# A norm's last tile and its square become operands of the column sums

## The chip, the cores and the metric

The kernel runs on one core of one Trainium2 chip. The metric is the device time of one execution in microseconds (us). On one core five engines run side by side and wait for each other over semaphores: TensorE (PE, with its weight loads as PEld), VectorE (DVE), ScalarE (ACT), GpSimd (POOL) and SyncE (SP), which issues the DMAs.

## The reference

Two layers of a diffusion block over 256 latent and 256 context tokens of width 1024 (feed-forward, a gated DeltaNet beside a convolution module, attention), then two layers of a hybrid attention block and a last RMS norm. What matters here are its norms:

```
def layer_norm(x, g, b):
    xf = x.astype(jnp.float32)
    mu = xf.mean(-1, keepdims=True)
    var = jnp.square(xf - mu).mean(-1, keepdims=True)
    return ((xf - mu) * lax.rsqrt(var + LN_EPS) * g + b).astype(x.dtype)
...
def rmsnorm(x, g):
    xf = x.astype(jnp.float32)
    y = xf * lax.rsqrt(jnp.mean(xf * xf, axis=-1, keepdims=True) + RMS_EPS)
    return (y * g.astype(jnp.float32)).astype(x.dtype)
```

Each needs, for every token, the sum over the 1024 channels of the squares, and a layer norm the sum of the values too.

## The kernel before

Activations lie with channels on the partitions and tokens along the rows: x is eight tiles of 128 channels by n tokens (`Xt[0]` to `Xt[7]`, `KD` = 8), where n is 512 while both token sets are carried (`T`) and 256 for the latent tokens alone (`L`). A sum over channels is therefore one over the eight tiles and then over the 128 partitions.

One Python generator, `order()`, yields the steps of the whole program in one order; each engine's program takes from it the steps that it knows and runs them in that order. No engine passes over a step that waits, so what stands behind a waiting instruction on its engine waits too. PSUM banks and scratch tiles come from small rotations (`Rot`): `get` hands out a buffer with the steps that must be over, `give` returns it. The two buffers for squares are `sqs`.

A norm's sums are built by the class `Sums`. `add` is called for each tile as it becomes ready: ACT squares it into a buffer of `sqs` (`square`, L2262), and the running sums `accS` (of values) and `accQ` (of squares) grow by one tile (`acc_pool`, L2967, on POOL for tiles 0 to 6, `acc_dve`, L2519, on DVE for the last one). With `both=False` (an RMS norm) there is no sum of values; then `accQ` takes every other square on POOL and `accS` the others on DVE. `finish` lets PE sum over the partitions: `colsum` (L1972) issues for each 128 tokens one matmul whose stationary operand is the 128x128 piece of the running sum and whose moving operand is one column of ones, so that PSUM gets one column of 128 tokens. An f32 matmul of this kind stands as two records in the trace (240 records for 120 matmuls). For a layer norm, `finish` issues: two fill matmuls (L1949, work on the modulation that is put here so that PE has something to do), the column sum of `accS`, one fill, the column sum of `accQ`, the spread of the mean over the partitions (L1978), one fill, the spread of the inverse deviation (L1978), four fills. Between them DVE works out mean and variance (L2526 to L2537) and ACT the square root (L2270). `Norm.tile` then subtracts (L2580), multiplies (L2586), modulates (L2591, L2288) and splits each tile into a high and a low half (ACT L2242, POOL L2963 or DVE) for the matmuls of the next linear layer (L1907, L1908, L1910). The high half is written over what the last fill reads, so L2242 waits for it.

There are eleven such norms: four layer norms of 512 tokens with fills (after feed-forwards 0, 1 and 2, and after the first mixer), the layer norm of four tiles in the convolution module (`conformer_norm`, 512 tokens, among the steps of the recurrent scan), a layer norm of 256 tokens with fills, one with linear matmuls in the fills' place (after feed-forward 3), and four RMS norms of 256 tokens (the memory's, the two layers' of the second block, the last one).

Of the kernel before, what the change touches and what calls it, by code (L numbers as in the profile page):

```python
# [14 lines left out]
D, T, L = 1024, 512, 256  # L15
# [218 lines left out]
def build(nc, nch, W, PRM, CST, XT, MT, OUT, stage="all"):  # L234
    ctx = ExitStack()
    with ctx:
# [27 lines left out]
        def P(name, a=0, b=None):  # L264
            t, o, w = at[name]
            return t[:, o + a:o + (w if b is None else b)]
# [69 lines left out]
        def order():  # L336
# [143 lines left out]
            def columns(n, squares):  # L480
                b, free, bi = banks.get()
                col, cfree, ci = cols_.get()
                u = new()
                yield "colsum", u, b, squares, n, free
                return u, b, bi, col, cfree, ci
# [14 lines left out]
            class Sums:  # L500
                def __init__(self, n, both=True, need=()):
                    self.n, self.both, self.count = n, both, 0
                    self.s, self.q, self.p = list(need), list(need), list(need)

                def acc(self, eng, dst, src, copy, need):
                    u = new()
# [3 lines left out]
                def add(self, ap, need, last=False):  # L510
                    sq, free, i = sqs.get()
                    sq = sq[:, 0:self.n]
                    u = new()
                    yield "square", u, sq, ap, need + free
                    eng = "dve" if last else "pool"
                    first = self.count == 0
                    self.count += 1
                    if not self.both and self.count % 2 == 0:
                        self.p = yield from self.acc("dve", accS, sq, self.count == 2, [("sq", u)] + self.p)
                        sqs.give(i, *self.p)  # L520
                        return
                    if self.both:
                        self.s = yield from self.acc(eng, accS, ap, first, need + self.s)
                    self.q = yield from self.acc(eng, accQ, sq, first, [("sq", u)] + self.q)
                    sqs.give(i, *self.q)

                def finish(self, count, eps, fills=(0, 0, 0)):
                    n, nb = self.n, self.n // 128
                    if not self.both:
                        yield from fill(fills[0])  # L530
                        c = yield from columns(n, [(accQ, self.q), (accS, self.p)])
                        pos["colsum"] = ("colsum", c[0])
                        yield from root(n, c, 1.0 / count, eps)
                        yield from fill(fills[1])
                        r = yield from root_spread(n, c)
                        yield from fill(fills[2])
                        return r
                    bs, sfree, si = banks.get()
                    us = new()
                    yield from fill(2)  # L540
                    yield "colsum", us, bs, [(accS, self.s)], n, sfree
                    yield from fill(1)
                    c = yield from columns(n, [(accQ, self.q)])
                    u, b, bi, col, cfree, ci = c
                    pos["colsum"] = ("colsum", u)
                    yield "moments", u, us, bs, b, col, nb, count, cfree
                    banks.give(si, ("ln_mean", u))
                    banks.give(bi, ("ln_var", u))
                    yield "deviation", u, col[:, 4:4 + nb], eps, ("ln_pos", u)
                    mean = yield from spread(n, col[:, 0:nb], [("ln_mean", u)])  # L550
                    yield from fill(1)
                    yield "inverse", u, col[:, 8:8 + nb], col[:, 4:4 + nb]
                    r = yield from root_spread(n, c)
                    yield from fill(4)
                    return mean, r
# [317 lines left out]
            def conformer_norm(freed, srcs):  # L873

                sums = Sums(T, need=freed + [("qe", 3, 1)])
                for m in range(4):
                    yield from sums.add(CF[m], [("conformer", 30, m)], m == 3)
                    yield CUT
                bs, sfree, si = banks.get()
                us = new()  # L880
                yield "colsum", us, bs, [(accS, sums.s)], T, sfree
                u, b, bi, col, cfree, ci = yield from columns(T, [(accQ, sums.q)])
                pos["cf_sums"] = ("colsum", u)
                yield CUT
                yield "moments", u, us, bs, b, col, 4, 512, cfree
                banks.give(si, ("ln_mean", u))
                banks.give(bi, ("ln_var", u))
                yield "deviation", "cf", col[:, 4:8], "eps5", ("ln_pos", u)
                yield CUT
                mean, mkey, mi = yield from spread(T, col[:, 0:4], [("ln_mean", u)])  # L890
                yield CUT
                yield "inverse", "cf", col[:, 8:12], col[:, 4:8]
                yield CUT
                r, rkey, ri = yield from spread(T, col[:, 8:12], [("inv", "cf")])
                cols_.give(ci, rkey)
                yield CUT

                def norm(m):
                    yield "conformer_norm", m, mean, mkey, r, rkey

                def silu(m):
                    w, free, i = tmps.get()
                    yield "conformer_silu", m, w, free
                    t = yield from dual(w, CM[m][0], CM[m][1], [("cf_silu", m), ("qe", 3, 1)], "dve")
                    tmps.give(i, t)
                    srcs.append((CM[m][0], CM[m][1], [t]))

                yield from norm(0)
                yield CUT
                for m in range(4):  # L910
                    if m < 3:
                        yield from norm(m + 1)
                    yield from silu(m)
                    yield CUT
                banks.give(mi, ("cfn", 3))
                banks.give(ri, ("cfn", 3))
                yield "sqrt_table",
# [965 lines left out]
        def tensor_program(pe, w):  # L1883
# [82 lines left out]
            def colsum(u, b, squares, n, free):  # L1966
                w.wait_ge(*done("cst"))
                w.all(free, done)
                for t in range(n // 128):
                    for i, (ap, need) in enumerate(squares):  # L1970
                        w.all(need, done)
                        ins = pe.matmul(b[:, t:t + 1], ap[:, 128 * t:128 * t + 128], P("ones")[:, 0:1], start=i == 0, stop=i == len(squares) - 1)  # L1972
                ins.then_inc(*sig("colsum", u))

            def spread(u, b, col, n, need):
# [1120 lines left out]
```

## Time and profile before

| | us |
|---|---|
| median of 3 runs | 2686.22 (2682.33 to 2690.29) |
| the profiled execution, its own time | 2689.78 |
| its span, first to last instruction | 2688.0 |
| PE busy in the span | 2550.3 (95%) |
| DVE, ACT, POOL busy | 1721.6 (64%), 1228.8 (46%), 666.7 (25%) |
| mean granted clock of TensorE | 0.976 of full speed |

The profiled execution lies 3.6 us above the median. PE's share says which engine is most in demand, yet not what a piece of work is worth: PE's sequence is fixed, and a matmul added to it costs its time wherever PE is what the others wait for. In the timeline the columns are: start, length (both us from the span's start), engine, line, operation, output and inputs, count of merged instructions, and in brackets the engine's idle time ahead of it and who ended it. The end of a matmul is modelled by the profiler, so the pace of matmuls is read from start to start.

### The profile page before, as it was taken

Reading aid. Unit: us, or ns where it says so; the run is one execution under the profiler, and the core shown is the slowest. Engines: PE = TensorE matmul, PEld = TensorE weight load, DVE = VectorE, ACT = ScalarE, POOL = GpSimd, SP = SyncE. Lnnn points to the kernel's source line nnn. Section 1 sums busy time; section 2 is a strip of 40 time slices with the busy share of each in tenths; the row PEclk is TensorE's granted clock in tenths of the full one; section 3 lists DMA queues with packets and bytes.
Section 4 is the critical chain, followed back from the end, with each engine's and each line's share of the span. In section 5 each row is a group of like instructions: output and inputs, shape, how many; then the busy total and the mean of one; then the engine's idle time right before and its main releaser. Section 6 shows DMA issues by size and latency. Waiting matters only on the chain.

```text
span 2688.0 us, 42913 instructions
## 1 busy us (share of the span) xinstructions
PE 2550.3 (95%) x16408; PEld 2195.1 (82%) x16408; DVE 1721.6 (64%) x3368; ACT 1228.8 (46%) x2326; POOL 666.7 (25%) x604
## 2 busy tenths in 40 slices
PE   8999999997879999999999998999989999999998
PEld 5777787886767888887888887789989889888888
DVE  4786476898866676355654455665654577746666
ACT  4223324751253533324333225655545577555684
POOL 1101122003213111112111113021125533655335
PEclk9999999998979999999999999999989999999999
DMA  6554441220003454433443532336544444544434
GB/s 270 170 189 150 157 170 66 79 87 2 3 1 103 154 184 156 162 136 110 159 162 102 200 122 80 125 110 188 181 142 134 148 137 134 167 139 146 142 126 142
DMA packets 119035, 358.52 MB, mean 133 GB/s; under 512 B 13104, under 2 KB 15280, under 8 KB 118448
## 3 DMA queue, kind: packets, MB, share of 16 engines
q1 hardware_dynamic: 118832, 355.78, 39.7%
q8 instruction: 131, 2.15, 0.3%
q14 instruction: 72, 0.59, 0.1%
HBM read 354.68 MB, written 1.05 MB: 132 GB/s over the span
## 4 chain that ended last, share of the span: by engine, by line
PE 74%; DVE 9%; ACT 6%; issue 3%; DMA 3%; POOL 2%; SPq 1%; DVEq 0%; ACTq 0%; POOLq 0%
PE ps L1907 20%; PE ps L1910 20%; PE ps L1908 20%; DMA ring<-w_stream 3%; ACT spl L2238 2%; PE ps L1949 1%; DVE spl L2484 1%; DVE big L2700 1%; PE ps L1972 1%; PE ps L2150 1%; PE ps L1919 1%; DVE work L2508 1%; DVE big L2508 1%; PE ps L1921 1%; PE ps L1920 1%
## 5 line engine op out<-in xcount | busy, mean ns | idle before, releaser
L1907 PE MATMUL ps<-bigr,spl 128*128 128x256 f32 (+1 forms) x3880 | 1322.3, 341 | 46.6 <-DVE spl L2484 24.4
L1910 PE MATMUL ps<-bigr,spl 128*128 128x256 f32 (+1 forms) x3880 | 1303.2, 336 | 5.4 <-POOL bigr L2963 5.0
L1908 PE MATMUL ps<-bigr,spl 128*128 128x256 f32 (+1 forms) x3880 | 1300.5, 335 | 0.0
L2484 DVE TENSOR_TENSOR spl<-ring,spl 128x512 fp32r<-128x512 f32 x840 | 665.0, 799 | 625.6 <-ACT spl L2238 621.7
L2238 ACT ACTIVATE spl<-ring 128x512 fp32r<-128x512 f32 x1024 | 632.1, 627 | 775.5 <-PE ps L1910 558.9
L1907 PEld LDWEIGHTS ps<-bigr,spl 128*128 128x128 f32 x3880 | 740.0, 191 | 148.0 <-issue 30.9
L1910 PEld LDWEIGHTS ps<-bigr,spl 128*128 128x128 f32 x3880 | 739.5, 191 | 86.7 <-POOL bigr L2963 11.9
L1908 PEld LDWEIGHTS ps<-bigr,spl 128*128 128x128 f32 x3880 | 740.7, 191 | 74.6 <-issue 1.7
L2963 POOL TENSOR_TENSOR bigr<-work,bigr 128x512 fp32r<-128x512 f32 (+1 forms) x200 | 210.0, 1055 | 940.1 <-ACT bigr L2242 940.1
L2958 POOL TENSOR_TENSOR spl<-ring,spl 128x512 fp32r<-128x512 f32 x184 | 249.9, 1359 | 286.6 <-ACT spl L2238 286.2
L2242 ACT ACTIVATE bigr<-work 128x512 fp32r<-128x512 f32 (+2 forms) x240 | 123.3, 517 | 269.3 <-DVE work L2568 164.4
L2967 POOL TENSOR_TENSOR work<-work,X 128x512 f32<-128x512 f32 (+1 forms) x36 | 41.0, 1139 | 218.5 <-DVE X L2562 218.5
L2700 DVE SCALAR_TENSOR_TENSOR big<-big,prm 128x512 f32<-128x512 f32 x120 | 94.7, 830 | 0.0
L2568 DVE TENSOR_TENSOR work<-work,ps 128x512 f32<-128x512 f32 (+1 forms) x88 | 54.5, 620 | 47.1 <-PE ps L1910 32.9
L2508 DVE CUSTOM_DVE_ANT_0 big<-big,prm 128x512 f32<-128x512 f32 x108 | 82.5, 764 | 0.0
L2508 DVE CUSTOM_DVE_ANT_0 big<-big,small 128x512 f32<-128x512 f32 x108 | 82.5, 764 | 0.0
L2262 ACT ACTIVATE work<-X 128x256 f32<-128x256 f32 (+1 forms) x80 | 39.3, 497 | 86.3 <-DVE X L2562 74.4
L2967 POOL TENSOR_TENSOR work<-work 128x512 f32<-128x512 f32 (+1 forms) x50 | 64.5, 1289 | 54.7 <-ACT work L2262 54.7
L2508 DVE CUSTOM_DVE_ANT_0 work<-big,small 128x512 f32<-128x512 f32 x84 | 69.6, 829 | 0.0
L2508 DVE CUSTOM_DVE_ANT_0 work<-big,prm 128x512 f32<-128x512 f32 x84 | 64.5, 768 | 0.0
L1972 PEld LDWEIGHTS ps<-cst,work 128*128 128x128 f32 x240 | 35.3, 216 | 24.7 <-POOL work L2967 7.0
L1919 PE MATMUL ps<-spl,bigr 128*128 128x512 f32 (+1 forms) x128 | 52.4, 409 | 1.8 <-DVE spl L2484 1.0
(307 smaller groups left out, 2423.5 us busy)
## 6 DMA issues: line engine op xcount, KB each, us to landing
ring<-w_stream SPq DMA_DIRECT2D x512, 512.0 KB, 3.5
big<-w_stream SPq DMA_DIRECT2D x278, 256.0 KB, 3.3
big<-w_stream SPq DMA_DIRECT2D x16, 512.0 KB, 11.4
X<-x_t SPq DMA_DIRECT2D x2, 1024.0 KB, 13.9
cst<-consts SPq DMA_DIRECT2D x1, 1537.5 KB, 9.5
X<-mem_t SPq DMA_DIRECT2D x1, 1024.0 KB, 5.7
out_t<-X SPq DMA_DIRECT2D x8, 128.0 KB, 2.1
prm<-params SPq DMA_DIRECT2D x1, 252.5 KB, 2.7
```

The costliest lines, as they stand in the source:

```text
L1907: pe.matmul(out, hi, x[0], start=k == 0, stop=False)
L1908: pe.matmul(out, lo, x[0], start=False, stop=False)
L1910: finish(pe.matmul(out, hi, x[1], start=False, stop=k == nk - 1), tile, key if k == nk - 1 else None)
L1919: pe.matmul(outs[i], src[0][:, a:b], hi, start=k == 0, stop=False)
L2238: act.activation(hi_half(h), raw_half(h), ACTF.Copy).then_inc(*sig("hi", h))
L2242: act.activation(hi, raw, ACTF.Copy).then_inc(*sig("dhi", u))
L2484: dve.tensor_tensor(lo_half(h), raw_half(h), hi_half(h), SUB).then_inc(*sig("lo", h, by="lo_dve"))
L2508: ins = dve.tensor_tensor_reduce(slot if s == conds - 1 else wk[7 + j % 2], slot, crow[s][h], 1.0, start, MUL, ADD, col)
L2700: ins = dve.scalar_tensor_tensor(two(CF[m]), YP[m][:, :, j:j + 256], a, two(CF[m]), MUL, ADD)
L2958: pool.tensor_tensor(lo_half(h), raw_half(h), hi_half(h), SUB).then_inc(*sig("lo", h, by="lo_pool"))
L2963: pool.tensor_tensor(lo, raw, hi, SUB).then_inc(*sig("dlo", u, by="dlo_pool"))
L2967: ins = pool.tensor_copy(dst, src) if copy else pool.tensor_tensor(dst, dst, src, ADD)
```

## The change

`add` no longer accumulates the last tile of a norm. It keeps the tile itself in `last` and its square in `last_sq`, and `colsum` gets them as further operands behind the running sums of the tiles before: values `accS`, then `Xt[7]`; squares `accQ`, then the square of tile 7; for an RMS norm `accQ`, `accS`, then the square. The buffer of the square goes back to `sqs` when the column sum is over, not after the addition.

`colsum` changes its loop: operand by operand instead of 128 tokens by 128 tokens, so that all matmuls on a running sum stand ahead of the wait for the last operand; and only the bank's first matmul carries the start flag. Where a column sum has one operand, its matmuls stay as they are.

```
     def add(self, ap, need, last=False):
...
         yield "square", u, sq, ap, need + free
-        eng = "dve" if last else "pool"
+        eng = "pool"
+        if last:
+            self.last, self.last_sq, self.sq_at = [(ap, need)], [(sq, [("sq", u)])], i
+            return
         first = self.count == 0
...
-                        c = yield from columns(n, [(accQ, self.q), (accS, self.p)])
+                        c = yield from columns(n, [(accQ, self.q), (accS, self.p)] + self.last_sq)
+                        sqs.give(self.sq_at, ("colsum", c[0]))
...
-                    yield "colsum", us, bs, [(accS, self.s)], n, sfree
+                    yield "colsum", us, bs, [(accS, self.s)] + self.last, n, sfree
                     yield from fill(1)
-                    c = yield from columns(n, [(accQ, self.q)])
+                    c = yield from columns(n, [(accQ, self.q)] + self.last_sq)
+                    sqs.give(self.sq_at, ("colsum", c[0]))
...
             def colsum(u, b, squares, n, free):
                 w.wait_ge(*done("cst"))
                 w.all(free, done)
-                for t in range(n // 128):
-                    for i, (ap, need) in enumerate(squares):
-                        w.all(need, done)
-                        ins = pe.matmul(b[:, t:t + 1], ap[:, 128 * t:128 * t + 128], P("ones")[:, 0:1], start=i == 0, stop=i == len(squares) - 1)
+                for i, (ap, need) in enumerate(squares):
+                    w.all(need, done)
+                    for t in range(n // 128):
+                        ins = pe.matmul(b[:, t:t + 1], ap[:, 128 * t:128 * t + 128], P("ones")[:, 0:1], start=i + t == 0, stop=i == len(squares) - 1, skip_group_check=True)
```

`conformer_norm` gets the same two operands as `finish` for a layer norm.

Counted over the program, DVE loses 18 additions: ten of 128x512 (two in each of the five norms of 512 tokens) and eight of 128x256 (two in each of the two layer norms of 256 tokens, one in each of the four RMS norms). PE gains 56 matmuls of 128x1: eight in each norm of 512 tokens, four in each layer norm of 256, two in each RMS norm. Nothing changes in the order on ACT, POOL and SP.

PE behind the last linear matmuls of feed-forward 0, before (L1972 is the column sum, L1949 a fill, L1978 a spread):

```order
L1910 MATMUL ps<-bigr,spl 128x512
L1949 MATMUL ps<-big,c 128x512 x2
L1972 MATMUL ps<-cst,work 128x1 x4
L1949 MATMUL ps<-big,c 128x512
L1972 MATMUL ps<-cst,work 128x1 x4
L1978 MATMUL ps<-cst,small 128x128 x4
L1949 MATMUL ps<-big,c 128x512
L1978 MATMUL ps<-cst,small 128x128 x4
L1949 MATMUL ps<-big,c 128x512 x4
```

The same place on PE now (lines shifted by seven: L1979 is the column sum, L1956 a fill, L1985 a spread):

```order
L1917 MATMUL ps<-bigr,spl 128x512
L1956 MATMUL ps<-big,c 128x512 x2
L1979 MATMUL ps<-cst,work 128x1 x4
L1979 MATMUL ps<-cst,X 128x1 x4
L1956 MATMUL ps<-big,c 128x512
L1979 MATMUL ps<-cst,work 128x1 x8
L1985 MATMUL ps<-cst,small 128x128 x4
L1956 MATMUL ps<-big,c 128x512
L1985 MATMUL ps<-cst,small 128x128 x4
L1956 MATMUL ps<-big,c 128x512 x4
```

Both column sums have doubled; all else keeps its place.

DVE among the steps of the scan, at the convolution module's norm, before (L2519 is the accumulation, the others are steps of the scan, from L2526 on the moments of the norm):

```order
L2770 SCALAR_TENSOR_TENSOR big<-big,small,ps 128x128 x8
L2779 TENSOR_TENSOR big<-big,ps 64x512 x2
L2788 TENSOR_TENSOR big<-big,ps 64x512 x2
L2519 TENSOR_TENSOR work<-work,big 128x512
L2519 TENSOR_TENSOR work<-work 128x512
L2758 TENSOR_TENSOR big<-big,ps 64x512 x2
L2770 SCALAR_TENSOR_TENSOR big<-big,small,ps 128x128 x8
L2788 TENSOR_TENSOR big<-big,ps 64x512 x2
L2526 TENSOR_SCALAR small<-ps 128x4
```

The same place on DVE now:

```order
L2777 SCALAR_TENSOR_TENSOR big<-big,small,ps 128x128 x8
L2786 TENSOR_TENSOR big<-big,ps 64x512 x2
L2795 TENSOR_TENSOR big<-big,ps 64x512 x2
L2765 TENSOR_TENSOR big<-big,ps 64x512 x2
L2777 SCALAR_TENSOR_TENSOR big<-big,small,ps 128x128 x8
L2795 TENSOR_TENSOR big<-big,ps 64x512 x2
L2533 TENSOR_SCALAR small<-ps 128x4
```

The two additions between the scan's steps are gone; on PE the sums further on (L1972, after the scan's L2132) grow from 8 matmuls to 16.

## Rows read from the trace of the kernel before

**Rows 1.** The page's chain that ended last: shares of the span by engine.

```profile
PE 74%; DVE 9%; ACT 6%; issue 3%; DMA 3%; POOL 2%; SPq 1%; DVEq 0%; ACTq 0%; POOLq 0%
```

**Rows 2.** Groups by line: busy us, mean ns | idle us ahead of them, releasers.

```profile
L1972 PE MATMUL ps<-cst,work 128*128 128x1 f32 x240 | 34.4, 260 | 16.7 <-POOL work L2967 6.8 <-ACT work L2262 4.8 <-ACT big L2246 2.1
```

**Rows 3.** Timeline of the layer norm after feed-forward 0, PE, ACT and DVE.

```profile
423.12 1.88 PE L1949 MATMUL ps<-big,c 128*128 128x512 f32 x4
...
424.23 0.63 ACT L2262 ACTIVATE work<-X 128x512 f32<-128x512 f32 x1 [2.67 <-DVE X L2562]
...
424.90 0.69 DVE L2519 TENSOR_TENSOR work<-work 128x512 f32<-128x512 f32 x1
...
425.07 1.02 PE L1972 MATMUL ps<-cst,work 128*128 128x1 f32 x8
...
425.96 1.10 PE L1949 MATMUL ps<-big,c 128*128 128x512 f32 x2
...
426.90 0.95 PE L1972 MATMUL ps<-cst,work 128*128 128x1 f32 x8
...
427.71 1.14 PE L1978 MATMUL ps<-cst,small 128*128 128x128 f32 x8
...
430.43 3.60 PE L1949 MATMUL ps<-big,c 128*128 128x512 f32 x8
...
434.15 0.63 ACT L2242 ACTIVATE bigr<-work 128x512 fp32r<-128x512 f32 x1 [2.20 <-PE ps L1949]
```

**Rows 4.** Timeline of the norm after feed-forward 2, the first column sum.

```profile
1605.51 1.02 PE L1972 MATMUL ps<-cst,work 128*128 128x1 f32 x8
```

**Rows 5.** Timeline of the scan around the convolution module's norm.

```profile
758.88 0.68 DVE L2519 TENSOR_TENSOR work<-work,big 128x512 f32<-128x512 f32 x1
...
760.19 1.40 DVE L2758 TENSOR_TENSOR big<-big,ps 64x512 f32<-64x512 f32 x2
...
761.03 2.75 PE L2116 MATMUL ps<-big 64*128 64x128 f32 x16 [2.34 <-DVE big L2758]
...
767.32 3.57 PE L1972 MATMUL ps<-cst,work 128*128 128x1 f32 x16
...
770.75 3.76 PE L2106 MATMUL ps<-big 128*128 128x128 f32 x16
```

**Rows 6.** Timeline of the layer norm of 256 tokens with fills, first column sum.

```profile
1783.58 0.50 PE L1972 MATMUL ps<-cst,work 128*128 128x1 f32 x4
```

**Rows 7.** Timeline of the layer norm after feed-forward 3, first column sum.

```profile
1984.93 0.50 PE L1972 MATMUL ps<-cst,work 128*128 128x1 f32 x4
```

**Rows 8.** Timeline of the memory's RMS norm, the column sums.

```profile
1656.09 1.87 PE L1972 MATMUL ps<-cst,work 128*128 128x1 f32 x8 [2.11 <-ACT big L2246]
```

**Rows 9.** Timeline of the second block's first RMS norm.

```profile
2002.50 0.58 PE L1972 MATMUL ps<-cst,work 128*128 128x1 f32 x2 [6.77 <-POOL work L2967]
2002.63 0.42 ACT L2262 ACTIVATE work<-X 128x256 f32<-128x256 f32 x1 [0.98 <-DVE X L2601]
...
2003.56 1.44 PE L1972 MATMUL ps<-cst,work 128*128 128x1 f32 x6 [0.47 <-DVE work L2519]
```

**Rows 10.** Timeline of the second block's second RMS norm, the column sums.

```profile
2341.89 0.95 PE L1972 MATMUL ps<-cst,work 128*128 128x1 f32 x8
```

**Rows 11.** Timeline of the last RMS norm.

```profile
2677.97 0.42 ACT L2262 ACTIVATE work<-X 128x256 f32<-128x256 f32 x1 [2.46 <-DVE X L2935]
...
2678.90 0.83 PE L1972 MATMUL ps<-cst,work 128*128 128x1 f32 x6 [1.30 <-DVE work L2519]
```

**Rows 12.** Stretches: length, busy us of PE, PEld, DVE, ACT, POOL; granted clock; DMA, GB/s.

```profile
424.84:428.25 3.41, 3.34 (x24) 2.73 (x24) 1.85 (x10) 0.02 (x1) 0.00 (x0) 1.00 0.01 2
1635.54:1638.95 3.41, 3.05 (x27) 2.97 (x27) 0.36 (x2) 1.22 (x5) 0.00 (x0) 1.00 0.90 350
1638.95:1642.36 3.41, 3.41 (x18) 3.41 (x17) 1.10 (x2) 1.61 (x4) 1.13 (x2) 0.50 0.01 4
761.72:775.37 13.65, 13.65 (x80) 12.87 (x80) 5.64 (x16) 5.78 (x13) 0.00 (x0) 0.50 0.01 1
```

More of the change, by code:

```diff
@@ L503, in __init__ @@
                     self.s, self.q, self.p = list(need), list(need), list(need)
+                    self.last, self.last_sq = [], []
                 def acc(self, eng, dst, src, copy, need):
@@ L880, in conformer_norm @@
                 us = new()
-                yield "colsum", us, bs, [(accS, sums.s)], T, sfree
-                u, b, bi, col, cfree, ci = yield from columns(T, [(accQ, sums.q)])
+                yield "colsum", us, bs, [(accS, sums.s)] + sums.last, T, sfree
+                u, b, bi, col, cfree, ci = yield from columns(T, [(accQ, sums.q)] + sums.last_sq)
+                sqs.give(sums.sq_at, ("colsum", u))
                 pos["cf_sums"] = ("colsum", u)
```

## Prediction

> **What bounds the kernel now.** I read the page's chain first: PE carries 74% of it, and no other engine more than 9% [rows 1]. So the question for each norm is not how busy DVE is, but whether PE waits there for the addition that goes, and how much PE work takes its place. The groups by line show that the column sums wait 16.7 us in all, and that the three largest releasers are a POOL addition (6.8) and ACT (4.8 and 2.1), not the DVE additions of L2519 [rows 2]. The same group gives 34.4 us busy for 240 records, or 120 matmuls, so these small matmuls aren't free. Then I read the timeline at each of the eleven norms.
>
> **The price of an added matmul.** In the norm after feed-forward 0 the first column sum, four matmuls (eight records), starts at 425.07 and the fill behind it at 425.96; the second starts at 426.90 and the spread behind it at 427.71 [rows 3]. That is 0.89 and 0.81 us, 0.21 us for a matmul at the full clock. At half clock sixteen records take from 767.32 to 770.75, 3.43 us for eight matmuls, 0.43 us each [rows 5]; four take 1.87 in the memory's norm [rows 8]. These stretches have one moving column per matmul, so the price is that of loading the 128x128 operand, not of the stream.
>
> A rule speaks for a much lower price. The Trainium skill (TensorE: Matmul & The Clock Gate, section Back-to-back issue gap) puts the isolated gap of a matmul of 1 to 64 moving columns at about 25 ns; by it the 112 added records would cost 2.8 us in the whole program. The same section says that with a weight load for each matmul the formula under-counts; the rows above are of just such pairs.
>
> **Four layer norms of 512 tokens with fills.** DVE's last addition runs from 424.90 to 425.59, but the column sum of the squares starts only at 426.90, behind a fill: that addition is hidden already. The one on the values is not quite: four fill records from 423.12, at 3.60 / 8 = 0.45 us each, are through at 424.9, and the sum starts at 425.07 [rows 3]. The gain is 0.2 us. In return each of the two sums gets four matmuls, 2 x 0.85 = 1.7 us. What is late next is PE itself: all from the first fill to the last is one PE sequence, and ACT's L2242, which starts the next linear layer, waited 2.20 us for the last fill, until 434.15 [rows 3]. So 1.5 us a norm reach the end. The other three look alike; in the last of them the sum starts at 1605.51 and also takes 1.02 [rows 4]. Sum: 4 x 1.5 = **+6.0 us**.
>
> **The convolution module's norm.** Here the additions are on the path: they begin at 758.88, the scan's step behind them starts at 760.19, and PE's L2116 waits 2.34 us for it [rows 5]. Without them this is up to 1.3 us earlier; I take 1.2. But eight matmuls are added on PE between the scan's L2132 and its L2106, which starts right behind the sums at 770.75. The clock is 0.50 in this whole stretch [rows 12], so they cost 3.4 us. The scan's other steps wait for L2106. Net **+2.2 us**; the bounds are -1.2 (the matmuls are hidden) and +3.4 (nothing is gained by the additions).
>
> **Two layer norms of 256 tokens.** Both sums start right behind PE's previous work, at 1783.58 and 1984.93, with no wait shown [rows 6, 7]. Four added matmuls each: 2 x 0.85 = **+1.7 us**.
>
> **Four RMS norms.** In the memory's, PE waited for ACT's L2246, not for the addition; two matmuls more at half clock are **+0.9** [rows 8]. In the second block's first, two records start at 2002.50 and six at 2003.56, released by the addition [rows 9]. Now eight records on the running sums can start at 2002.50 and, at 0.22 us each at this clock, last till 2004.3, longer than the square (till 2003.05), and four more end at 2005.2; before, six from 2003.56 ended at 2004.9. That is **+0.3**: the wait is gone, and work fills it and more. In the second block's second norm PE never waited: **+0.4** [rows 10]. In the last norm of all the wait is real and the place is at the end of the program: before, six records start at 2678.90; now the eight on the running sums are over before the square, which ends at 2678.39, and the last four end about 2678.85, against 2679.55: **-0.7** [rows 11].
>
> Where the square's buffer goes back later, the next user is a tile that waits for the same column sum anyway. That ACT, POOL and SP keep their order costs nothing; the 18 freed places on DVE are worth something only where DVE was waited for, which is counted above.
>
> Sum: 6.0 + 2.2 + 1.7 + 0.9 + 0.3 + 0.4 - 0.7 = **+10.8 us** on the span of 2688.0. The profiled execution lies 3.6 us above the median, so on the median of 2686.22 this gives 2697.0.
>
> **The clock in the four norms with fills.** The granted clock stays at 1.00 from 424.84 to 428.25, where 24 PE records stand, the two sums of eight among them. From 1635.54 to 1638.95, in which sixteen records of column sums stand close together with no fill between, it was 1.00 too, but fell to 0.50 right behind, for 3.41 us, although PE had been busy by its records for 3.05 of 3.41 us [rows 12]. What PE did before it fell was mostly column sums. After the change the four norms have sixteen records, one fill, and sixteen records. I expect the clock to fall behind them in some executions and norms; I take two of the four. Each costs half of 3.41 us, 1.7, as the stretch is PE's; two make **+3.4**. The Trainium skill (TensorE: Matmul & The Clock Gate, section What's actually happening) says that a gate passes a share of the clock's pulses by how busy the PE has been recently, and that throttled is the default. Row and rule agree in direction; the size of the term is from the row alone. The forecast is 2686.2 + 10.8 + 3.4 = **2700 us**.
>
> **The rivals.** (1) Heavier falls: the clock falls in all four norms and stays down twice as long, 4 x 3.4 = 13.6 in place of 3.4: 2711. For it speaks that a stretch at 0.50 in the scan lasted 13.65 us [rows 12]; against it that fills and spreads stand right behind the sums here.
>
> (2) Not slower, by the clock in the scan. Half clock holds from 761.72 to 775.37, behind PE's wait of 2.34 us that the additions were part of [rows 5, 12]. Should the wait, now about 1.1 us, no longer bring the clock down, 13.65 us of PE work take half: -6.8, and the eight added matmuls cost 1.7 and not 3.4. With that the sum is 10.8 - 6.8 - 1.7 = +2.3, and with no falls in the four norms 2688.5, no change. It decides at whether the wait's rest still lowers the clock. Against it: a column sum is what stood ahead of the fall at 1638.95, eight more of them are added here, and the wait doesn't go away.
>
> (3) The added matmuls are as good as free, by the skill's gap formula or since their loads hide behind other matmuls. By rows they would cost nothing and the gains stay: 4 x 0.2 + 1.2 + 0.7 = 2.7, so 2683.5. With the 2.8 us of that page's formula it would be 2686.3. Against it are four direct intervals [rows 3, 5].
>
> (4) The sums on the path in the norms, but half of them hidden elsewhere (the scan's share, the 256-token norms behind a later DVE or DMA limit): about +6, 2692, no change.
>
> **How the numbers follow.** About 0.3%, or 8 us, is what a measurement of this kernel can tell from no change. Forecast case (PE's added work, the clock falling in none to four norms, 2696 to 2704): 0.60. Heavier falls: 0.14. The scan's clock: 0.09. Half hidden: 0.11. Free matmuls: 0.06, half of it beyond -8 us only if something is gained that I don't see, so 0.03 for faster. Slower by over 0.3% (above 2694.3): 0.60 + 0.14 = 0.74; within: 0.23; faster: 0.03. The range runs from 2689, which leaves out the free matmuls and most of the scan's clock, to 2708, which leaves out the worst of the heavier falls.
>
> **What would show it.** In the profile of the changed kernel: 352 records of column sums instead of 240, at the same 0.21 us a matmul; from the first fill to L2242's start in the norm after feed-forward 0, 12.5 us instead of 11.0, without a stretch at 0.50, or some 14 with one; in the scan, L2116's wait down by 1.2 and sums of 6.9 us; in the last norm no wait for DVE, the end 0.7 earlier. The prediction is wrong if a stretch with sixteen records takes as long as one with eight, if ACT's L2242 doesn't wait for the last fill any more, or if the scan runs at another clock.

## The result, and the profile after

| | before | after |
|---|---|---|
| median (us) | 2685.14 (2682.33 to 2690.29, 8 runs) | 2693.53 (2690.32 to 2700.83, 8 runs) |
| ratio to before | | 1.0033, 95% interval 1.0020 to 1.0046 |
| the profiled execution, time (span) | 2689.78 (2688.0) | 2693.3 (2691.5) |

The change makes the kernel slower, by 8.4 us between the medians and by 8.9 us (5.4 to 12.4) by the ratio. The predicted time was 2700, the sum of the terms +14.2. The sum of the terms was about 5 us too large, and by the experiments most of that is one term, that of the scan. In this part a us figure with an interval is a ratio less one, times the median of before on the same chip.

The page after: the busy times, the chain's shares and the two largest groups of column sums.

```profile
PE 2558.1 (95%) x16520; PEld 2204.4 (82%) x16520; DVE 1709.8 (64%) x3350; ACT 1228.2 (46%) x2326; POOL 667.0 (25%) x604
...
PE 75%; DVE 9%; ACT 5%; issue 3%; DMA 3%; POOL 2%; SPq 1%; DVEq 0%; ACTq 0%; POOLq 0%
```

```profile
L1979 PE MATMUL ps<-cst,work 128*128 128x1 f32 x304 | 39.9, 253 | 14.8 <-POOL work L2974 6.8 <-ACT work L2269 5.0 <-ACT big L2253 2.1
...
L1979 PE MATMUL ps<-cst,X 128*128 128x1 f32 x40 | 5.3, 250 | 0.0
```

DVE is 11.8 us less busy, and its share of the chain is the 9% of before [rows 1]: what went was not on the path in most places. The column sums have 304 + 40 records here and 8 more on a tile of the scan's buffer, 352, where there were 240 [rows 2]. Those on a norm's last tile itself show no wait.

PE in the norm after feed-forward 0, after (for [rows 3]; L1956 is a fill, L1979 a column sum, L1985 a spread), and what ACT does behind the last fill:

```profile
419.81 1.88 PE L1956 MATMUL ps<-big,c 128*128 128x512 f32 x4
421.53 0.95 PE L1979 MATMUL ps<-cst,work 128*128 128x1 f32 x8
422.34 1.03 PE L1979 MATMUL ps<-cst,X 128*128 128x1 f32 x8
423.23 1.10 PE L1956 MATMUL ps<-big,c 128*128 128x512 f32 x2
424.17 2.30 PE L1979 MATMUL ps<-cst,work 128*128 128x1 f32 x16
426.33 2.06 PE L1985 MATMUL ps<-cst,small 128*128 128x128 f32 x8
428.18 1.91 PE L1956 MATMUL ps<-big,c 128*128 128x512 f32 x2
429.88 1.91 PE L1985 MATMUL ps<-cst,small 128*128 128x128 f32 x8
431.59 3.91 PE L1956 MATMUL ps<-big,c 128*128 128x512 f32 x8
...
435.62 0.63 ACT L2249 ACTIVATE bigr<-work 128x512 fp32r<-128x512 f32 x1 [2.46 <-PE ps L1956]
```

The same in the norm after feed-forward 2, after (for [rows 4]):

```profile
1609.73 1.88 PE L1956 MATMUL ps<-big,c 128*128 128x512 f32 x4
1611.45 0.95 PE L1979 MATMUL ps<-cst,work 128*128 128x1 f32 x8
1612.26 1.03 PE L1979 MATMUL ps<-cst,X 128*128 128x1 f32 x8
1613.15 1.10 PE L1956 MATMUL ps<-big,c 128*128 128x512 f32 x2
1614.10 1.84 PE L1979 MATMUL ps<-cst,work 128*128 128x1 f32 x16
1615.80 1.14 PE L1985 MATMUL ps<-cst,small 128*128 128x128 f32 x8
...
1622.24 0.63 ACT L2249 ACTIVATE bigr<-work 128x512 fp32r<-128x512 f32 x1 [2.20 <-PE ps L1956]
```

And stretches of the profile after: length, busy us of PE, PEld, DVE, ACT, POOL; granted clock; DMA, GB/s.

```profile
421.98:425.39 3.41, 3.41 (x27) 2.93 (x26) 0.33 (x2) 0.00 (x0) 0.00 (x0) 1.00 0.00 0
425.39:432.22 6.83, 6.83 (x25) 5.50 (x25) 2.52 (x6) 0.30 (x1) 3.09 (x6) 0.50 0.02 5
1611.45:1614.86 3.41, 3.41 (x27) 2.93 (x25) 0.41 (x3) 0.02 (x1) 0.00 (x0) 1.00 0.00 0
858.88:862.29 3.41, 3.41 (x13) 2.38 (x12) 1.73 (x5) 0.30 (x1) 0.00 (x0) 0.50 0.00 0
1237.76:1241.17 3.41, 3.41 (x13) 2.70 (x13) 1.65 (x5) 0.30 (x1) 0.00 (x0) 0.50 0.00 0
763.31:766.72 3.41, 3.41 (x32) 3.08 (x29) 1.52 (x6) 0.00 (x0) 0.00 (x0) 0.50 0.00 0
766.72:770.13 3.41, 3.41 (x32) 3.41 (x32) 1.39 (x4) 1.91 (x2) 0.00 (x0) 1.00 0.00 0
770.13:773.54 3.41, 3.41 (x17) 3.38 (x17) 1.01 (x3) 2.75 (x9) 0.00 (x0) 0.50 0.00 0
```

The second norm shows the added matmuls by themselves: 1611.45, 1612.26, 1613.15, then 1.70 us for eight, so 0.20 to 0.22 us each, and from the first fill to L2249 12.51 us instead of 11.03 [rows 3]. In the first norm the same distance is 15.81: the clock fell to 0.50 behind the first sums, from 425.39 to 432.22, and 6.83 us of PE's work at half the clock cost 3.4. In the norms at 858 and 1237 it fell for 3.41 us each. Before, none of the four had a fall.

In the scan, after (for [rows 5]; L2123 is the step behind the wait, L2113 the step behind the sums):

```profile
761.21 1.83 PE L2123 MATMUL ps<-big 64*128 64x128 f32 x16 [1.14 <-DVE big L2765]
762.97 3.40 PE L2139 MATMUL ps<-big 64*64 64x128 f32 x32
766.30 1.24 PE L1979 MATMUL ps<-cst,work 128*128 128x1 f32 x8
767.40 1.03 PE L1979 MATMUL ps<-cst,big 128*128 128x1 f32 x8
768.30 1.93 PE L1979 MATMUL ps<-cst,work 128*128 128x1 f32 x16
770.08 3.66 PE L2113 MATMUL ps<-big 128*128 128x128 f32 x16
773.67 2.07 PE L2123 MATMUL ps<-big 64*128 64x128 f32 x16
```

The wait is 1.20 us shorter, as forecast. But the sixteen sums take 3.78 us (766.30 to 770.08), where eight took 3.43 before and 6.9 was forecast: the clock is up from 766.72 to 770.13. Of the 13.65 us at half clock [rows 12], 6.83 are left.

PE's sums in the last norm, after (for [rows 11]):

```profile
2682.06 0.95 PE L1979 MATMUL ps<-cst,work 128*128 128x1 f32 x8
2683.18 0.61 PE L1979 MATMUL ps<-cst,work 128*128 128x1 f32 x4 [0.17 <-ACT work L2269]
```

The wait of 1.30 us for DVE is now one of 0.17 for ACT's square, and the stage is 0.85 us shorter. A part of that comes from `colsum`'s new loop order and not from the addition that went. PE's sums in the last norm of e3_big, a kernel described below, in which this norm keeps its addition and has the new loop alone:

```profile
2673.57 0.50 PE L1985 MATMUL ps<-cst,work 128*128 128x1 f32 x4
2675.15 0.61 PE L1985 MATMUL ps<-cst,work 128*128 128x1 f32 x4 [1.08 <-DVE work L2532]
```

Four records now stand ahead of the wait and four behind it, where it was two and six [rows 11], and that gives 0.23 us (the same in e5_cf; nothing, 0.0, in a second trace of the kernel before).

To see where time goes, I took from both traces the start of every matmul that is neither a column sum nor a fill, and how much later (or earlier) the same matmul stands after than before. How that shift grows over each stage (us, against the profile of before):

```
                              after  e1_dup  e3_big  e5_cf  e9_dropcf  e10_dropall
norm after feed-forward 0      4.74    5.08    1.46   0.00    0.00      -0.28
scan, the wait                -1.20    0.00    0.00  -1.20   -1.20      -1.20
scan, to the end of the sums
  and the slow stretch        -1.38   -0.28   -3.37  -1.41   -4.78      -4.78
norm at 853                    3.14    1.79    3.14   0.00    0.01      -0.31
norm at 1228                   3.14    5.08    3.15   0.00    0.00      -0.30
norm after feed-forward 2      1.43    1.78    1.43   0.00    0.00      -0.31
256 tokens, with fills         0.85    0.89    0.00   0.00    0.00       0.00
256 tokens, feed-forward 3     0.72    0.72   -0.01  -0.01    0.00       0.00
2nd block's second RMS norm    0.45    0.45    0.00   0.00    0.00       0.00
last RMS norm                 -0.85    0.22   -0.23  -0.23   -0.39      -1.63
```

A norm of 512 tokens gives 1.43 to 1.46 without a fall, 3.14 with one of 3.41 us, 4.74 to 5.08 with one of 6.83.

### The profile page after: what moved, and what is told of

Same layout as the page of the kernel before. It is cut to its first block, busy times and chain, and to the rows that moved or that the text cites. A ratio compares the mean times of both kernels' runs of the same rounds, so it can differ in the third digit from the quotient of the medians.

```text
span 2691.5 us, 43078 instructions
## 1 busy us (share of the span) xinstructions
PE 2558.1 (95%) x16520; PEld 2204.4 (82%) x16520; DVE 1709.8 (64%) x3350; ACT 1228.2 (46%) x2326; POOL 667.0 (25%) x604
## 4 chain that ended last, share of the span: by engine, by line
PE 75%; DVE 9%; ACT 5%; issue 3%; DMA 3%; POOL 2%; SPq 1%; DVEq 0%; ACTq 0%; POOLq 0%
PE ps L1914 20%; PE ps L1917 20%; PE ps L1915 20%; DMA ring<-w_stream 3%; ACT spl L2245 2%; PE ps L1979 1%; PE ps L1956 1%; DVE big L2707 1%; DVE spl L2491 1%; PE ps L2157 1%; DVE work L2515 1%; PE ps L1985 1%; PE ps L1926 1%; DVE big L2515 1%; PE ps L1928 1%
## 5 line engine op out<-in xcount | busy, mean ns | idle before, releaser
L1917 PEld LDWEIGHTS ps<-bigr,spl 128*128 128x128 f32 x3880 | 739.0, 190 | 86.4 <-POOL bigr L2970 11.8
L2249 ACT ACTIVATE bigr<-work 128x512 fp32r<-128x512 f32 (+2 forms) x240 | 123.4, 517 | 267.3 <-DVE work L2575 163.0
L1979 PEld LDWEIGHTS ps<-cst,work 128*128 128x128 f32 x304 | 41.5, 206 | 21.4 <-POOL work L2974 7.0
L1979 PE MATMUL ps<-cst,work 128*128 128x1 f32 x304 | 39.9, 253 | 14.8 <-POOL work L2974 6.8
```

Source lines behind the costliest of these rows:

```text
L1917: finish(pe.matmul(out, hi, x[1], start=False, stop=k == nk - 1), tile, key if k == nk - 1 else None)
L2249: act.activation(hi, raw, ACTF.Copy).then_inc(*sig("dhi", u))
```

## The experiments

The first theory, as recorded: PE's added matmuls and the clock that falls behind them in the four norms are the loss, and the additions were worth little. The rival, which the profile after made strong: the additions gone from the scan gain more than their 1.2 us, since the slow stretch behind the wait shrinks too. Each ratio is to the kernel before on the same chip. All kernels here but e12_same have the change's loop order in `colsum`, also where they keep the additions; for a norm with one operand per sum that changes nothing, for the four RMS norms it is the 0.23 us above in the last one and nothing that a trace shows in the others.

### The matmuls alone, in all norms (e1_dup)

```
+            DEFER = ()
...
-                    eng = "pool"
-                    if last:
+                    eng = "dve" if last else "pool"
+                    if last and self.defer:
...
+                if dup:
+                    for t in range(n // 128):
+                        ins = pe.matmul(b[:, 16 + t:17 + t], ap[:, 128 * t:128 * t + 128], P("ones")[:, 0:1], start=False, stop=t == n // 128 - 1, skip_group_check=True)
```

`defer` is false in every norm here, so all additions stay on DVE.

> The kernel before with all of DVE's additions kept; only the 56 matmuls of 128x1 are added: the last operand of each norm's column sum is summed a second time, into PSUM columns that nobody reads. Theory (the added PE work is what the change costs): all of the cost and none of the gains, so more than the change itself: 4 x 1.7 in the norms with fills, 1.7 to 3.4 in the scan, 1.7 in the two norms of 256 tokens, about 2.5 in the RMS norms, together +13, and some 1.6 us for each norm in which the clock falls behind the sums, so +13 to +19 over before, 2698 to 2704. Rival (the cost comes from the square's buffer or the waits that moved, and small matmuls are nearly free): within 3 us of before, 2685 to 2688.

Measured: 2702.05 against 2683.97, ratio 1.0065 (1.0048 to 1.0083), +17.4 us (12.9 to 22.3). In its trace two norms have falls of 6.83 us. That the matmuls hide is out: 56 of them cost 0.31 us each on average, the falls of the clock included, more than the 0.21 at which they stand in the timeline.

### The change with fewer matmuls (e2_one)

```
-                    for t in range(n // 128):
+                    for t in range(1 if len(squares) > 1 and i == len(squares) - 1 else n // 128):
```

> The change, but of the last operand only the first 128 tokens are summed (one matmul where the change has two or four); the other tokens lack the last tile, so this leaves out part of each norm. Waits and buffers are those of the change; 18 of the 56 added matmuls are left. Theory (PE work): 38 matmuls at 0.21 us less than the change, some at half clock, 8 to 10 us less, and no fall of the clock in the four norms: 2683 to 2687, about before. Rival (moved waits or buffers cost): as the change, 2692 to 2695.

Measured: 2681.42, ratio 0.9993 (0.9981 to 1.0005), -1.9 us (-5.1 to +1.3). The trace has no fall in the four norms, and the norms cost 0.09 to 0.14 us each instead of 1.43: two matmuls of 0.21 less the 0.3 that the additions were worth there. With 38 of the 56 matmuls away, the loss is gone.

### The four norms of 512 tokens with fills alone (e3_big)

```
-                    if last:
+                    if last and self.defer:      (set in these four norms only)
```

> Only the four layer norms of 512 tokens with fills get the new operands; all others add the last tile on DVE as before. Theory: 4 x 1.5 of PE work and falls of the clock in two or three of the four at 1.6 each: +9 to +11 over before, 2694 to 2696, so as slow as the whole change. Rival (the cost lies in the RMS norms and the scan): +0 to +3.

Measured: 2693.40 (2685.78 to 2703.11), ratio 1.0034 (1.0022 to 1.0046), +9.1 us (5.9 to 12.3). The recorded terms for these norms were 6.0 and 3.4, together 9.4. Two of the four have a fall of 3.41 us in the trace. So these four alone are as slow as the whole change, and the other seven norms together come out about even, though they get 24 of the 56 matmuls.

### Fills between the sums (e4_fills)

```
-    yield "colsum", us, bs, [(accS, self.s)] + self.last, n, sfree
+    yield "colsum", us, bs, [(accS, self.s)], n, sfree, "a"
+    yield from fill(more)
+    yield "colsum", us, bs, self.last, n, [], "b"
...
-                    yield from fill(4)
+                    yield from fill(4 - 2 * more)
```

The squares' sum is split in the same way.

> The change with the same work in another order: in the norms with fills one fill is put between the running sum's matmuls and the last operand's, in each of the two column sums, and two fills less stand at the end. Theory (the clock falls since too many column sums stand close together): no stretch at 0.50 in the four norms, each shift from the first fill to the next linear layer back at 1.5 us, so 3 to 5 us less than the change: 2689 to 2691. Rival (the clock falls by the amount of column sums, wherever they stand, or by chance): falls as before the reorder, 2693 to 2694.

Measured: 2689.54, ratio 1.0023 (1.0013 to 1.0032), +6.2 us (3.5 to 8.6). PE in the norm after feed-forward 0 of this kernel, and its granted clock there:

```profile
419.17 0.95 PE L1990 MATMUL ps<-cst,work 128*128 128x1 f32 x8
419.98 1.10 PE L1967 MATMUL ps<-big,c 128*128 128x512 f32 x2
420.93 0.95 PE L1990 MATMUL ps<-cst,X 128*128 128x1 f32 x8
421.74 1.10 PE L1967 MATMUL ps<-big,c 128*128 128x512 f32 x2
```

```profile
419.17:425.24 6.07, 6.07 (x40) 4.63 (x38) 0.40 (x3) 0.03 (x1) 0.00 (x0) 1.00 0.00 0
```

As much work, in another order, and the four norms grow by 1.4 to 1.6 us with no fall at the sums. But the expectation held only in part: in two of the four the clock fell a little later, in the linear layer behind the norm, where neither the kernel before nor the change has a fall:

```profile
433.13:436.54 3.41, 3.41 (x10) 2.64 (x9) 2.58 (x5) 1.06 (x2) 1.51 (x2) 0.50 0.40 132
1238.67:1242.08 3.41, 3.41 (x9) 2.64 (x8) 3.00 (x5) 0.81 (x2) 1.93 (x2) 0.50 0.24 80
```

Each costs about 1.6 us there, outside the stages of the table. So this run doesn't show that the order takes the falls away; two fills less at the norm's end may have moved them. In the medians it is 2.7 us of gain on the change by the ratios, which their intervals don't separate.

What ties the falls to the added matmuls is the count over all traces. In the nine traces without them in these norms (the kernel before and e5_cf to e12_same) there is no fall in any of the 36 norms. In the three with all of them in a row (the change, e1_dup, e3_big) there are seven falls in twelve norms.

### The scan's norm: four ways

But for the loop order only `conformer_norm` differs from the kernel before. In e5_cf it is as in the change; in e6_cfdup the additions stay and eight matmuls are added; in e9_dropcf the additions go and nothing is added, so the last tile is missing from its sums.

```
e5_cf      [(accS, sums.s)] + sums.last          [(accQ, sums.q)] + sums.last_sq
e9_dropcf  [(accS, sums.s)]                      [(accQ, sums.q)]
e6_cfdup   as before, and each matmul once more into columns 16 to 19
```

> Only the conformer norm behind the scan is changed: its last tile and square are operands of the column sums, with the two additions on VectorE gone; the other eight norms are as before. My theory, as corrected by the runs so far: the two additions gone give 1.2 us, and the matmuls added cost 1.7 us at the full clock and 3.4 us at half, so 0.5 to 2.2 us over the kernel before, about +1. The recorded theory (the stretch stays at half clock) says +2.2. Rival: the slow stretch behind the scan is shortened by the change itself, and then it is about 3 us faster than before.

> The kernel before with every addition of VectorE kept, and in the conformer norm alone the matmuls over the last tile and its square added as duplicates (the sums are then of one operand more than the reference has, so the values differ). Shows the matmuls alone: +1.7 us if they run at the full clock, +3.4 us at half; against the kernel with the additions removed it should be 1.2 us longer. Rival: that the matmuls keep the clock up and the stretch is shorter, 0 or below.

> Only the conformer norm behind the scan: its last two additions on VectorE are gone and no matmul is added (the last tile and its square are left out of its sums). Prices the wait by itself. Recorded term: the additions gone give 1.2 us, so about 1 us faster than before. Rival, that the shorter wait of TensorE also shortens the slow stretch behind it (13.65 us at half clock in two profiles of an unchanged scan, 6.83 in one, 6.83 in four with the change): 1.2 + 3.4 = 4.6 us faster at most.

The expectation of e6_cfdup describes its matmuls wrongly: like those of e1_dup they are over the running sums a second time, into columns that nobody reads, so nothing of the computation is left out.

| scan's norm | ratio (95%) | us | wait of the step | step to step | at half clock |
|---|---|---|---|---|---|
| e12_same: nothing changed | 1.0000 (0.9990 to 1.0010) | 0 | 2.34 | 13.31 | 13.65 |
| e6_cfdup: matmuls only | 1.0019 (1.0009 to 1.0030) | +5.1 (2.4 to 8.0) | 2.34 | 13.28 | 10.24 |
| e5_cf: both | 0.9992 (0.9981 to 1.0004) | -2.1 (-5.1 to +1.1) | 1.14 | 12.03 | 6.83 |
| e9_dropcf: additions gone only | 0.9971 (0.9959 to 0.9983) | -7.8 (-11.0 to -4.6) | 1.14 | 9.09 | 3.41 |

Step to step is from the end of the wait to the start of the same step one chunk later (L2116 of before); the time at half clock is what lies around it. The scan of e12_same, PE's timeline and the stretch:

```profile
759.29 2.64 PE L2116 MATMUL ps<-big 64*128 64x128 f32 x16 [2.34 <-DVE big L2758]
761.87 3.68 PE L2132 MATMUL ps<-big 64*64 64x128 f32 x32
765.48 3.57 PE L1972 MATMUL ps<-cst,work 128*128 128x1 f32 x16
768.91 3.76 PE L2106 MATMUL ps<-big 128*128 128x128 f32 x16
```

```profile
760.13:773.78 13.65, 13.65 (x81) 12.87 (x80) 5.65 (x16) 6.03 (x14) 0.00 (x0) 0.50 0.00 1
```

And of e9_dropcf:

```profile
758.02 1.84 PE L2129 MATMUL ps<-big 64*128 64x128 f32 x16 [1.14 <-DVE big L2771]
759.79 3.47 PE L2145 MATMUL ps<-big 64*64 64x128 f32 x32
763.19 2.06 PE L1985 MATMUL ps<-cst,work 128*128 128x1 f32 x16
765.11 2.03 PE L2119 MATMUL ps<-big 128*128 128x128 f32 x16
```

```profile
760.05:763.46 3.41, 3.41 (x34) 3.08 (x30) 1.46 (x7) 0.00 (x0) 0.00 (x0) 0.50 0.00 0
763.46:766.87 3.41, 3.41 (x32) 3.41 (x32) 2.45 (x7) 2.05 (x3) 0.00 (x0) 1.00 0.00 0
```

The same matmuls in the same number: eight sums take 1.92 us instead of 3.43, the step behind them 2.03 instead of 3.7, since the clock comes back at 763.46 and not at 773.78. All that was taken away are the two additions and with them 1.20 us of PE's wait. The shorter wait gives 1.20, the clock 4.8 (the two scan rows of the stage table), 6.0 together, inside the measured interval. The recorded gain of 1.2 for the additions is about a sixth of the measured 7.8. The 4.6 that I had put down as the most is at the very edge of its interval.

The matmuls in their turn cost 5.1 us beside the additions and 5.7 (7.8 less 2.1, with an interval of roughly 1 to 10) without them. That is above the 1.7 to 3.4 of the record, but 3.4 lies within both intervals. In the traces of e5_cf and e9_dropcf the difference is 2.94 us step to step; the clock is what it is made of here too, 6.83 against 3.41 us at half.

Is the long stretch chance? Of five traces in which the scan is as before, four have 13.65 us there (before, e7_rms, e11_ln256, e12_same) and one 6.83 (e3_big). Of the seven in which the additions are gone, three with all the matmuls have 6.83 (the change, e5_cf, e8_best), one 3.41 (e4_fills), the three with two or no added matmuls 3.41 (e2_one, e9_dropcf, e10_dropall). In the two in which the additions stay and matmuls are added (e1_dup, e6_cfdup) it is 10.24. There is chance in it: e3_big alone, its wait unchanged, gains 3.37 us in the stage table. But the two groups hardly overlap, and it is the medians of e9_dropcf against before that settle it. Why the clock comes back sooner behind a shorter wait, these runs don't show.

### All additions gone, no matmul added (e10_dropall)

The edit is that of e9_dropcf, in all eleven norms; each leaves its last tile out of its sums.

> The change in all eleven norms, without any matmul over the last tile or its square (they are left out of the sums): all 18 additions of VectorE gone, 120 matmuls as before. By the recorded terms the gains alone are 4 x 0.2 + 1.2 + 0.7 = 2.7 us. Rival, that the scan's clock gains too: up to 6 us faster. If it is no faster than before at all, the additions were hidden everywhere and only the matmuls count.

Measured: 2675.19 against 2684.79, ratio 0.9961 (0.9947 to 0.9975), -10.5 us (-14.2 to -6.7). Of this 7.8 are the scan's (e9_dropcf); the rest is 2.7. The record has 1.5 for it, 0.2 for each of the four norms and 0.7 for the last; the trace has 0.28 to 0.31 for each of the four and 1.63 for the last, 2.8 together (of the 1.63 some belongs to the loop order and to two matmuls fewer behind the square). So the additions were worth 10.5 us and not 2.7, and the matmuls that take their place cost 19.4 (8.9 + 10.5; with both intervals some 14 to 25), or 17.4 beside the additions (e1_dup).

### The small norms (e7_rms, e11_ln256), and the best mixture (e8_best)

The same switch as in e3_big: set in the four RMS norms, in the two layer norms of 256 tokens, and in the scan's and the last.

> Only the four norms without a mean over 256 tokens or fewer (memory, second block's two, the last) are changed as in the change, the five with a mean are as before. The recorded terms say +0.9 +0.3 +0.4 -0.7 = +0.9 us; by the trace of the changed kernel, without the slow stretches of one execution, about 0 to +1. Rival: the memory's slow stretches grow and it is +3 us.

> Only the two layer norms of 256 tokens are changed. Recorded term +1.7 us; by the steps of the changed kernel's trace +0.85 and +0.72 = +1.6. Rival: half hidden, under +1.

> Only the two norms are changed in which TensorE was waiting for the additions: the conformer norm behind the scan and the last norm. -1.2 and +1.7 to +3.4 for the one, -0.7 to -0.85 for the other: -0.3 to +1.5 us, which cannot be told from the kernel before. Rival (every removed wait is a gain, matmuls are free): -2 us or more.

> The kernel before, nothing changed, as one more trace of its slow stretches and as the measure of what two equal kernels differ by here: ratio 1.000 within 0.0012. If the long stretch at half clock behind the scan belongs to the kernel, it shows 13.65 us again; if it is chance, 3.41 to 10.24.

Measured: e7_rms 1.0004 (0.9995 to 1.0012), +1.1 us (-1.3 to +3.2) for a recorded +0.9. e11_ln256 1.0007 (0.9997 to 1.0016), +1.9 us (-0.8 to +4.3) for a recorded +1.7. e8_best 0.9995 (0.9983 to 1.0007), -1.3 us (-4.6 to +1.9): removing the two real waits and paying for them on PE can't be told from the kernel before. The unchanged kernel gave 1.0000 within 0.0010. No version here that computes the whole norms beats the kernel before.

## Why the prediction was right, and where it was not

The direction, the size and the two large causes in the norms came out. The median of 2693.5 lies in the stated range but below its likeliest part, 2696 to 2704, and one term, that of the scan, had the wrong sign; the total came out as near as it did because that term is small beside the 9.4 us of the four norms.

| | recorded | measured alone |
|---|---|---|
| four norms with fills, work and clock | 6.0 + 3.4 = 9.4 | 9.1 (5.9 to 12.3), e3_big |
| the scan's norm | +2.2 | -2.1 (-5.1 to +1.1), e5_cf |
| two layer norms of 256 | +1.7 | 1.9 (-0.8 to 4.3), e11_ln256 |
| four RMS norms | +0.9 | 1.1 (-1.3 to 3.2), e7_rms |
| sum | 14.2 | 10.0; all at once 8.9 (5.4 to 12.4) |

**The bound and the price.** PE's sequence was the path in the norms, and a matmul added to it cost 0.20 to 0.22 us as read from the rows of before. The rival of free matmuls falls with e1_dup. The Trainium skill (TensorE: Matmul & The Clock Gate, section Back-to-back issue gap) gives about 25 ns for the isolated gap and says that it under-counts where a load goes with each matmul, as here; the measured 17.4 us stand against the 2.8 that were estimated from it.

**The four norms.** From the first fill to the linear layer's first activation 12.51 us, forecast 12.5; 15.81 with a fall, forecast some 14, as the fall was 6.83 us long and not 3.41. The hidden addition was worth 0.3 and not 0.2.

**The clock there.** The row at 1635.54 in [rows 12], a stretch of column sums close together with a fall behind it, led to falls that did come. "Two of the four, 1.7 each" is what e3_big's trace shows, and its median fits; the change's own trace has three falls, of 6.83, 3.41 and 3.41 us, 6.7 us in that execution. That the added matmuls bring them is shown by the count over the traces; that their standing close together is the reason is not, since in e4_fills two falls came later instead.

**The scan, the step that failed.** "The clock is 0.50 in this whole stretch, so they cost 3.4 us. Net +2.2": this took the clock of one profile as a property of the place and priced new work at it, while the same edit took away half of the wait ahead of it. The condition was written down as rival (2), "should the wait, now about 1.1 us, no longer bring the clock down", and given 0.09, with the argument that the wait doesn't go away and that more column sums stand there. The wait did not go away, the clock still fell, but it came back sooner: 6.83 us of 13.65 at half. It is also the prediction's own sign of being wrong, "if the scan runs at another clock". By the trace that gives -1.2 for the wait, -3.4 for the stretch and +2.0 for the matmuls, -2.6 us. The rival as I wrote it, the whole stretch at full clock, did not happen either: its -6.8 was twice too large. The error of 4.3 us (2.2 forecast, -2.1 measured) is most of the 5.3 between the recorded sum and the measured one.

**The RMS norms.** The last norm gave 0.85 for 0.7, of which 0.23 is the loop order's, its wait for DVE gone; the second block's second 0.45 for 0.4. The two read at half clock, +0.9 and +0.3, lie beside slow stretches that move from one execution to the next by more than the terms. Where they lie as before, the memory's norm can be read: it grows by 0.79 us in e7_rms and by 0.85 in e4_fills, and by 0.0 in e11_ln256, where nothing of it was changed but the loop order. The second block's first grows by 0.1 us and not 0.3 (the change, e4_fills, e7_rms). The sum of the four is in order by e7_rms, whose expectation miscounts the norms with a mean: there are seven and not five.

**The rivals.** Heavier falls (2711) did not come on average: e3_big's +9.1 is what two falls of 3.41 us would give. Half hidden (+6, 2692) is near to the measured time, yet for another reason: nothing was hidden in the 256-token norms, 0.85 and 0.72 us as forecast, and the scan gained.

What stays open: e6_cfdup costs 5.1 us (2.4 to 8.0) while its trace shows no more scan time than before (13.28 against 13.31 us); that execution has two slow stretches elsewhere (at 1127 and 1499). One trace for each kernel doesn't show how long its slow stretches are on average, so whether eight matmuls there cost more than their own time stays open too.

## What to carry to other kernels

Moving a sum's last operand from VectorE to TensorE is worth the wait removed less the matmuls added, and where TensorE already bounds the stage this is a loss: here 10.5 us gained and about 19 paid. Before pricing work in a stretch at half clock, ask whether the edit changes what stands ahead of it; a shorter wait was worth five times its own length here by the trace, and a profile of the same kernel a second time tells how much of the stretch is chance. Whether small matmuls that must be added are better spread between wide ones than issued in one row is not settled: e4_fills had no fall at its sums, two behind them, and a gain of 2.7 us on the change that the intervals don't separate. A loop order that puts all that is ready ahead of a wait cost nothing and gave 0.23 us in the last norm.

## What was not expected of the hardware

A wait of 2.34 us had 13.65 us at half clock behind it in four of five traces; the same code with the wait at 1.14 us had 3.41. So 1.20 us less of waiting gave 6.0 us by the trace and 7.8 (4.6 to 11.0) by the medians.

TensorE busy by its records is no sign that the clock holds. From 421.98 to 425.39 it was busy for all of 3.41 us at full clock, with 27 records, 25 of them column sums, and the clock fell at 425.39. From 1611.45 to 1614.86 the same kernel shows as much, with 24 column sums, and it did not fall. The two are not like for like: the first ends where the clock changed, the second was laid at the start of its sums. The Trainium skill (TensorE: Matmul & The Clock Gate, section What's actually happening) has the gate follow how busy the PE has been recently; if busy is what the trace's column says, the first stretch doesn't agree with that. What decides is not in that column, and these runs don't show it.
